# Four of ten plain gate tiles go from the mixer's matmul stream into the merge's pairs of seven block products

### What does this kernel compute?

```python
def _hybrid_mixer(h, mem, w_in, b_in, ...):
    proj = h @ w_in + b_in
    (a_qkv, a_z, a_beta, a_alpha, b_glu, b_z, c_q, c_kv, c_z,
     d_x, d_z, e_q, e_z, gates) = jnp.split(proj, offsets, axis=-1)
    ...   # y_a delta rule, y_b long convolution, y_c sliding window, y_d recurrence, y_e attention to mem
    ys = jnp.stack([y_a, y_b, y_c, y_d, y_e], axis=2)
    branch_out = jnp.einsum('bsnw,nwd->bsnd', ys, w_br)
    gate = jax.nn.sigmoid(gates.reshape(B, S, N_BRANCHES, D_MODEL))
    merged = jnp.sum(gate * branch_out, axis=2)
    return merged @ w_out
```

### What was edited?

The two last tiles of branches 4 and 1 leave the stream (units 60 to 63 of its order) and become two more pairs of the merge. T_END, the planned time at which the stream's last unit ends, is 38 us smaller; T_AFTER and the plan of the windows stay.

```diff
 BRANCHES = (0, 3, 2, 4, 1)
-EARLY_GATES = [b * DC + t for b in BRANCHES for t in (DC - 2, DC - 1)]
+LATE_PAIRS = BRANCHES[3:]
+EARLY_GATES = [b * DC + t for b in BRANCHES if b not in LATE_PAIRS for t in (DC - 2, DC - 1)]
 IN2_ORDER = (list(range(12, 16)) + list(range(12))
              + ["ab", 16, 17, 28, 29, 54, 18, 19, 24, 25, 55, 26, 27, 20, 21, 56, 30, 31, 32, 57, 33, 22, 23, 58]
-             + [34, 35, 36, 37, 59, 38, 39, 40, 41, 60, 42, 43, 44, 45, 61, 46, 47, 48, 49, 62, 50, 51, 52, 53, 63])
+             + [34, 35, 36, 37, 59, 38, 39, 40, 41, 42, 43, 44, 45, 46, 47, 48, 49, 50, 51, 52, 53])
...
-T_BAND, T_MEM, T_LRU, T_DELTA, T_PERIOD, T_AFTER, T_END = 90.0, 20.0, 70.0, 272.0, 46.0, 716.0, 1013.0
+T_BAND, T_MEM, T_LRU, T_DELTA, T_PERIOD, T_AFTER, T_END = 90.0, 20.0, 70.0, 272.0, 46.0, 716.0, 975.0
...
-GATE_PAIRS = [b * DC + t for b in BRANCHES for t in (0, 2, 4) if (b, t) != (BRANCHES[0], 0)]
+GATE_PAIRS = [b * DC + t for b in BRANCHES for t in (0, 2, 4, 6) if (b, t) != (BRANCHES[0], 0) and (t < 6 or b in LATE_PAIRS)]
```

### What does the profiler show before the change?

The page is one execution under the profiler, slowest core; times in us unless marked ns, Lnnn a source line. Parts: engine busy times, 40 slices in busy tenths (PEclk is TensorE's granted clock), DMA queues, the critical chain, the costliest instruction groups (busy, mean ns, idle before and its releaser), DMA issues. The chain is left out here.

```text
span 3012.2 us, 42534 instructions
## 1 busy us (share of the span) xinstructions
PE 2886.7 (96%) x16915; PEld 2289.6 (76%) x16915; DVE 1748.5 (58%) x2371; ACT 1198.0 (40%) x1838; POOL 627.6 (21%) x359
## 2 busy tenths in 40 slices
PE   8999898999999999999999999999999999989996
PEld 6676567788887888777677777778788788877885
DVE  4556767565554222665558777767565333348856
ACT  4334755343333111444643333323333333545332
POOL 1111013334443222430000000000000344422233
PEclk9999999999999999999999999999999999999998
DMA  4222000333335222343632112214332233457543
GB/s 157 97 84 74 22 22 12 114 141 112 112 112 223 88 95 94 134 163 118 126 101 64 57 68 68 75 53 152 105 116 91 91 112 123 154 206 267 213 148 123
DMA packets 146340, 337.97 MB, mean 112 GB/s; under 512 B 12640, under 2 KB 53856, under 8 KB 145888
## 3 DMA queue, kind: packets, MB, share of 16 engines
q1 hardware_dynamic: 119072, 270.49, 27.4%
q10 hardware_dynamic: 27072, 64.76, 5.5%
HBM read 234.54 MB, written 97.52 MB: 110 GB/s over the span
## 5 line engine op out<-in xcount | busy, mean ns | idle before, releaser
L2405 PE MATMUL psum<-normed_hi,w_hi 128*128 128x512 f32 x984 | 418.4, 425 | 4.0 <-PEq L185 3.4
L2407 PE MATMUL psum<-normed_hi,w_lo 128*128 128x512 f32 x984 | 386.0, 392 | 0.0
L2406 PE MATMUL psum<-normed_lo,w_hi 128*128 128x512 f32 x984 | 384.9, 391 | 0.0
L1556 POOL TENSOR_TENSOR w_lo<-raw,w_hi 128x1024 fp32r<-128x1024 f32 x79 | 198.1, 2509 | 657.3 <-ACT w_hi L1238 618.0
L2405 PEld LDWEIGHTS psum<-normed_hi,w_hi 128*128 128x128 f32 x984 | 185.6, 189 | 50.7 <-issue 14.5
L3807 POOL TENSOR_TENSOR w_lo<-raw,w_hi 128x1024 fp32r<-128x1024 f32 x1 | 3.4, 3448 | 1043.2 <-ACT w_hi L2047 1043.2
L2407 PEld LDWEIGHTS psum<-normed_hi,w_lo 128*128 128x128 f32 x984 | 185.3, 188 | 40.7
L2406 PEld LDWEIGHTS psum<-normed_lo,w_hi 128*128 128x128 f32 x984 | 185.9, 189 | 36.8 <-issue 6.2
L2047 ACT ACTIVATE buffer<-psum,par 128x512 f32<-128x512 f32 (+1 forms) x131 | 93.3, 713 | 290.2 <-PE psum L2407 276.1
L1238 ACT ACTIVATE w_hi<-raw 128x1024 fp32r<-128x1024 f32 x79 | 83.2, 1053 | 290.7 <-PE psum L1118 254.7
L1851 DVE TENSOR_TENSOR res<-psum,res 128x512 f32<-128x512 f32 x80 | 55.2, 691 | 211.1 <-PE psum L1118 211.1
(11 more groups left out here) (572 smaller groups left out, 7293.7 us busy)
## 6 DMA issues: line engine op xcount, KB each, us to landing
raw<-in_w_in SPq DMA_DIRECT2D x75, 512.0 KB, 4.2
scratch_in<-buffer ACTq DMA_DIRECT2D x59, 512.0 KB, 2.7
raw<-in_w_mlp SPq DMA_DIRECT2D x42, 512.0 KB, 3.5
scratch_gate<-gate_out ACTq DMA_DIRECT2D x60, 256.0 KB, 2.0
gate_in<-scratch_gate SPq DMA_DIRECT2D x27, 512.0 KB, 4.3
scratch_hid<-hidden_out ACTq DMA_DIRECT2D x44, 256.0 KB, 4.2
split_plain<-scratch_y SPq DMA_DIRECT2D x20, 512.0 KB, 7.0
raw<-in_w_br SPq DMA_DIRECT2D x18, 512.0 KB, 4.7
```

The lines of the kernel that those rows point to most:

```text
L1556: pool.tensor_tensor(to[1].lo, to[0], to[1].hi.bitcast(F32), ALU.subtract).then_inc(w_lo, 1)
L2405: pe.matmul(out, hi, xh, start=k == 0, stop=False)
L2406: pe.matmul(out, hi, xl, start=False, stop=False)
L2407: mm = pe.matmul(out, lo, xh, start=False, stop=k == DC - 1)
```

### How long did it take before?

| | before |
|---|---|
| median of three executions | 3017.93 us |
| the profiled execution | 3014.02 us, span 3012.2 us |
| TensorE busy | 2886.7 us, 96% of the span |
| VectorE busy | 1748.5 us, 58% |
| ScalarE busy | 1198.0 us, 40% |
| GpSimd busy | 627.6 us, 21% |
| mean granted TensorE clock | 0.987 |

### What happened to the run time?

Run time went up by 0.53%.

The changed kernel took 3032.33 us (median of five executions, 3031.76 to 3041.68); the kernel before, run beside it, 3020.74 us (3017.3 to 3022.22). The ratio on record is 1.0053, with a 95% interval of 1.0039 to 1.0066 (the two medians by themselves give 1.0038): slower by 0.4 to 0.5%, where 0.1% faster was forecast.

The account below looks back on a forecast made before the run. TensorE was taken to bound the kernel before and after the move. The terms -5.4 + 1.5 + 1 gave about -3 us, so 3015 us, range 3010.5 to 3020.5.

Parts of the forecast that it names:

- The arithmetic of the move: Windows and merge: 192 plain-tile matmuls (43.5 us) become 168 in two pairs (38.1 us), worth 5.4 us if both stay full.
- the sum: Whole kernel: -5.4 us for the move, +1.5 for the windows, +1 at the barrier, about -3 us, giving 3015 us.
- the price of the windows standing closer: Windows: about 0.6 us less TensorE work covers each softmax; 1 to 2 us lost over all 24.
- the slack: Last window, between softmax end and transposes: 0.9 us before the change, of which some 0.3 us should be left.
- The end of the phase: After the last window: about one unit covers copy and store; the barrier's gap of about 2.9 us may grow about 1 us.
- The forecast of the other side: Softmax chain paces the windows: 12 us of waits, 2 us at the barrier, about 3026 us; slower by over 0.2%: 0.11.

### Why was the prediction wrong?

**The arithmetic of the move nearly held in each stage, but only about half of the net gain showed.** Four plain tiles are 192 matmuls and two pairs are 168, a gain of 5.4 us if TensorE stays full. With the softmax's exponentials moved ahead of the bias passes in ScalarE's order, the stretch from the first window to the merge shrank from 292.5 to 250.9 us, 41.6 of the 43.5 us expected, and the merge grew by 41.0 us against 38.1, with some 3.4 us lost to a lower clock right after its barrier. That kernel took 3015.38 us against 3018.2 us of the kernel before beside it, 0.999 of it (0.9981 to 0.9999). That this is the forecast's 3015 us is chance: it is another kernel, and what it gives back is one wait of 1.4 us and work lost to the clock after the barrier, where the sum had put 1.5 us for the windows and 1 us for a longer barrier.

**The step that failed is the price of the windows standing closer.** The prediction said that windows "may wait a few tenths of a us each" and took "1 to 2 us for all 24". They cost 18 us in the profiled execution, the stretch from the first window to the merge being 267.0 us long where 292.5 - 43.5 = 249.0 was due: 13.4 us of waits, at six windows of 1.4 to 2.7 us, with 18 windows not waiting at all, and most of the rest as work lost at the lower clock (some 3.6 us). The main cause of the slower kernel is ScalarE's order, which makes five of the six waits, 12.0 us. The shortened plan gives a stream unit 8.35 us, so six units fall on five windows of 10 us, and in every fifth window the bias pass of a unit that is not done yet, and a weight copy of 1.06 us, stand right ahead of the softmax's exponentials. In the last window the exponentials began 3.4 us after their input was ready. Moving only the place of the exponentials in the order took the stretch from 267.0 to 250.9 us; giving the old kernel the same pace, with no tile moved, made the same six waits of 13.4 us in sum and 3036.42 us, against 3018.2. So the pace makes the loss, through the order.

**Why the slack misled.** The prediction read a slack of 0.9 us in the last window, reckoned that 0.3 us would be left, and treated the softmax's 6.3 us as fixed. But that chain runs through ScalarE between other work, and in the last window it became 9.6 us. One window of the old trace could not show this, since the old plan kept copies at other phases; even there the exponentials of window 21 were 0.9 us late, with slack to take it up. That ScalarE was busy for 40% of the span said nothing about it, as an engine that runs its instructions in order can be idle while the one that matters stands second. The Trainium skill, page PSUM — Partial Sum Buffer, section Engine vs sequencer instructions, says that the queues of ScalarE, VectorE and GpSimd are strict FIFO; the trace agrees, ScalarE standing idle for 5.81 us ahead of the pass while the exponentials' input was ready for the last 1.3 of them.

**The end of the phase cost nothing.** About 1 us was added for the barrier; the gap was 2.86 us in both kernels, so one unit behind the last window was enough cover here. With the changed kernel's stream at its old pace (T_END 952.1) and no unit behind that window, the window waited 5.33 us, the gap grew to 4.90 us and the kernel took 3026.06 us.

**The forecast of the other side had the size, not the form.** It spoke of half a us in each of 24 windows, 12 us, and 3026 us. The waits came to 13.4 us, in six windows, with the clock's loss on top and none of the 2 us at the barrier; the kernel took 3032.33 us. Spread evenly it would have called for wider spacing; lumped as it is, another phase will do: T_END 985 alone, with less stream work per window, gave 3021.41 us.

### What carries over to other kernels?

Where two periodic sequences are merged into one fixed order, a change of one period changes every phase between them. List the phases of the plan before and after, and look in each engine's order for work that waits for a later event and stands just ahead of a step of the tight chain. A slack read from one repetition holds for that phase only, so read it for all, on the engine in the middle of the chain too. When a chain's helper engine is far from full, moving the chain's step ahead in that engine's order is the first thing to try; here it cost the kernel that did not need it nothing clear (ratio 1.0009, 0.9999 to 1.0019).

### What did the runs show of the hardware?

A wait of TensorE can cost more than its length, but does not each time. In the changed kernel the clock averaged 0.97 of its higher level in the stretches with waits of 1.40 and 2.00 us (13 us apart) and of 2.30 us, about 1.8 us lost in each; after waits of 2.66, 2.68 and 2.34 us later in the same execution it stayed at 1.00. The kernel before with its stream spread to 8.36 us a unit, with the same waits, had a mean clock of 0.98 from its first window to the merge, against 0.99 here. What decides it was not tested. After the 2.86 us gap at the barrier the clock dropped in the changed kernel with the exponentials moved ahead, and neither in the kernel before nor in the changed one:

```profile
2330.00:2350.00 20.00, 17.14 (x63) 13.60 (x63) 16.65 (x9) 13.81 (x13) 6.72 (x3) 0.83 0.42 158
```

That costs about 3.4 us of work, over half of the 5.4 us that the move is to win, and it may be why this kernel's gain stayed below that. Eight of the nine profiled executions have this gap at 2.85 or 2.86 us; over the 20 us that begin with it the clock was 1.00 in three of them, 0.91 in three and 0.83 in two, so the length of the gap alone does not decide it.
